# Norms between the later stages of a two-block transformer taken per block of 128 tokens, the products before them issued to match, and the first expert's selection built earlier

**Profiler page.** One profiled execution on the slowest core, in us unless ns is written; L12 is line 12 of the kernel. 1 busy time (PEld: TensorE's weight loads), 2 busy tenths in 40 slices (PEclk: granted clock), 3 DMA queues, 4 the chain that ended last, 5 costly groups with the idle time before them and its releaser, 6 DMA issues.

```text
span 2394.3 us, 38794 instructions
## 1 busy us (share of the span) xinstructions
PE 2210.5 (92%) x15310; PEld 2043.9 (85%) x15310; DVE 1563.7 (65%) x1739; ACT 1190.5 (50%) x1206; POOL 9.8 (0%) x22
## 2 busy tenths in 40 slices
PE   7999987799889879989986999999999999999997
PEld 6888787799888779989876999989898998989896
DVE  6774144444555454454645789878787888888787
ACT  2300023334336533433642667767676766667674
POOL 0000000000000000000000000000000000000000
PEclk9999898899989989999997999999999999999998
DMA  7243241355543245554323799989898898989894
GB/s 285 105 152 112 71 157 71 115 184 191 196 176 124 99 137 188 187 199 177 115 97 123 275 358 337 355 310 348 307 351 320 341 339 326 357 311 356 309 348 154
DMA packets 76345, 542.45 MB, mean 227 GB/s; under 512 B 9121, under 2 KB 9265, under 8 KB 11810
## 3 DMA queue, kind: packets, MB, share of 16 engines
q1 hardware_dynamic: 72128, 524.32, 59.2%
q0 software_dynamic: 2080, 10.40, 1.2%
q10 hardware_dynamic: 1986, 5.41, 0.6%
HBM read 539.05 MB, written 1.05 MB: 226 GB/s over the span
## 4 chain that ended last, share of the span: by engine, by line
PE 86%; DVE 6%; ACT 4%; issue 3%; ACTq 0%; DVEq 0%
PE psum L750 11%; PE psum L1071 10%; PE psum L1048 9%; PE psum L1051 9%; PE psum L1052 9%; PE psum L595 6%; PE psum L656 6%; PE psum L642 6%; PE psum L762 5%; PE psum L608 3%; PE psum L621 2%; PE psum L1015 1%; DVE w_l L1967 1%; PE psum L1060 1%; PE psum L585 1%
## 5 line engine op out<-in xcount | busy, mean ns | idle before, releaser
L1967 DVE TENSOR_TENSOR w_l<-ring,w_h 128x2048 fp32r<-128x2048 f32 x338 | 773.7, 2291 | 177.6 <-ACT w_h L1241 176.5
L1241 ACT ACTIVATE w_h<-ring 128x2048 fp32r<-128x2048 f32 x338 | 647.0, 1914 | 166.4 <-PE psum L1048 122.4
L1048 PE MATMUL psum<-w_h,xe_h 128*128 128x256 f32 x1792 | 520.1, 290 | 23.0 <-issue 20.6
L1051 PE MATMUL psum<-w_l,xe_h 128*128 128x256 f32 x1792 | 511.5, 285 | 0.0
L1052 PE MATMUL psum<-w_h,xe_l 128*128 128x256 f32 x1792 | 511.4, 285 | 0.0
L1048 PEld LDWEIGHTS psum<-w_h,xe_h 128*128 128x128 f32 x1792 | 347.6, 194 | 26.0 <-issue 23.1
L1051 PEld LDWEIGHTS psum<-w_l,xe_h 128*128 128x128 f32 x1792 | 347.9, 194 | 0.0
L1052 PEld LDWEIGHTS psum<-w_h,xe_l 128*128 128x128 f32 x1792 | 347.5, 194 | 0.0
L1650 DVE TENSOR_TENSOR wf_l<-ring,wf_h 128x2048 fp32r<-128x2048 f32 x66 | 151.3, 2292 | 168.2 <-ACT wf_h L1235 168.2
L1624 DVE TENSOR_TENSOR wp_l<-ring,wp_h 128x2048 fp32r<-128x2048 f32 x54 | 123.7, 2292 | 168.5 <-ACT wp_h L1253 168.5
L750 PE MATMUL psum<-xf_h,wf_h 128*128 128x256 f32 x704 | 201.4, 286 | 4.5 <-DVE xf_l L1642 2.4
(11 more groups left out here) (340 smaller groups left out, 3720.7 us busy)
## 6 DMA issues: line engine op xcount, KB each, us to landing
ring<-in_stream SPq DMA_DIRECT2D x499, 1024.0 KB, 4.9
big<-in_bc POOLq DMA_DIRECT2D x11, 512.0 KB, 5.0
big<-in_na_bias POOLq DMA_DIRECT2D x2, 2048.0 KB, 8.0
big<-in_mem ACTq DMA_DIRECT2D x1, 1024.0 KB, 8.5
h<-in_x SPq DMA_DIRECT2D x1, 1024.0 KB, 7.5
r_k<-in_sgu_ln ACTq DMA_DIRECT2D x1, 1024.0 KB, 22.3
big<-in_s_c ACTq DMA_DIRECT2D x1, 1024.0 KB, 30.0
out_dram<-ysum ACTq DMA_DIRECT2D x1, 1024.0 KB, 4.0
```

The lines of the kernel that those rows point to most:

```text
L1048: first = nc.tensor.matmul(out, xe_h[:, k, :], wh[:, k, :], start=(k == 0), stop=False)
L1051: nc.tensor.matmul(out, xe_h[:, k, :], wl[:, k, :], start=False, stop=False)
L1241: nc.scalar.activation(w_h[:, n % SPLITS, :], ring[:, n % SLOTS, :], ACT.Copy).then_inc(w_high, 1)
L1967: V.tensor_tensor(w_l[:, n % SPLITS, :], ring[:, n % SLOTS, :], w_h[:, n % SPLITS, :].bitcast(F32), ALU.subtract).then_inc(w_split, 1)
```

**Starting point.**

| what | value |
|---|---|
| median of three runs | 2394.29 us (2392.45 to 2394.78) |
| profiled execution | 2396.11 us, span 2394.3 us |
| mean granted TensorE clock | 0.957 |
| TensorE busy | 2210.5 us, 92% |
| VectorE busy | 1563.7 us, 65% |
| ScalarE busy | 1190.5 us, 50% |
| chain of waits, by engine | PE 86%, DVE 6%, ACT 4%, issue 3% |

**Computes.**

```python
# end of the first block
h = h + swiglu(rms_norm(h, ffn_norm_g), w_gate, w_up, w_down)      # D_FF = 2816
x = rms_norm(h, final_norm_g)
# second block
x = layer_norm_2(x, emb_ln_g, emb_ln_b)
for layer in range(2):
    m = mixer_block(x, w_in[layer], ..., w_out[layer])
    x = layer_norm_2(DEEPNORM_ALPHA * x + m, ln1_g[layer], ln1_b[layer])
    f = swiglu_2(x, ...) if layer == 0 else moe_swiglu(x, w_router, ...)
    x = layer_norm_2(DEEPNORM_ALPHA * x + f, ln2_g[layer], ln2_b[layer])

def moe_swiglu(x, w_router, w_gate, w_up, w_down):     # 8 experts, top 2
    logits = xt @ w_router
    top_vals, top_idx = lax.top_k(logits, TOP_K)
    top_w = jax.nn.softmax(top_vals, axis=-1)
    ...
    for e in range(N_EXPERTS):
        y = y + combine[:, e:e + 1] * swiglu_2(xt, w_gate[e], w_up[e], w_down[e])
```

**Patch.**

- The last two down products of both feed-forward layers are issued for block 0 first and then for block 1, and `down_done` counts each block of the last.
- The sums, the norms and the transposes are done per block. A block's norm has its own square root on ScalarE.
- In the mixers TensorE takes block 0 of the first two input products (`projb` 0 and 1) ahead of the transposes of block 1.
- The last of four output products has one unit for each block, and the statistics of columns 0 to 511 of `h` are taken while the third runs.
- The router takes block 0 before block 1 is transposed.
- At the end of a feed-forward layer the splits of two weight chunks of the next stage (`wp_part`, `wp_rest`) come behind the split of the last hidden activations, not between its parts.
- The feed-forward layers' banks follow the rotation, so that block 0's sums lie in the banks that the first transposes take.
- `pick` of the first expert is built as soon as the positions are there, and `move_xe(1)` comes ahead of the scaling of `ysum`.

```diff
...
@@ -179,15 +179,16 @@
     for m in range(2):
-        add(f"t_in{m}", 4)
-        add(f"projb{m}", 5)
+        u += [(f"t_in{m}", 0), (f"t_in{m}", 1), (f"projb{m}", 0), (f"projb{m}", 1), (f"t_in{m}", 2), (f"t_in{m}", 3)]
+        u += [(f"projb{m}", i) for i in range(2, 5)]
         add(f"qk{m}", 4)
...
         add(f"bsw{m}", 4)
-        add(f"out{m}", 4)
+        add(f"out{m}", 3)
+        add(f"last{m}", TB)
         add(f"t_mid{m}", 4)
...
@@ -474,6 +475,21 @@
+        def ff_bank(name, i):
+            return (UNIT_AT[({"ffn": "t_in0", "dense": "t_in1"}[name], 0)] + 2 + i) % BANKS
+        def acc_bank(name, b, c):
+            return (UNIT_AT[({"ffn": "t_in0", "dense": "t_in1"}[name], 0)] + (6 if b else 0) + c) % BANKS
+        def quarter(dst, u):
+            return dst[:, 4 * (u % 2):4 * (u % 2) + 4, (u // 2) * P:(u // 2 + 1) * P]
+        def in_fours(ap):
+            return ap.rearrange("p (k t) -> p k t", k=4)
         def halves(ap):
...
@@ -586,6 +602,16 @@
                     close_unit(last, (u0, u))
+            def block_transposes(u0, src, b):
+                for half in range(2):
+                    u = (u0, 2 * b + half)
+                    open_unit(pe, u)
+                    for k in range(4):
+                        last = nc.tensor.transpose(bank(u)[:, k * P:(k + 1) * P],
+                                                   src[:, b, (4 * half + k) * P:(4 * half + k + 1) * P], ident[:, :])
+                    close_unit(last, u)
...
@@ -646,18 +672,23 @@
+            def split_b_block(unit, chunk, b, at):
+                wh, wl = split_chunk(chunk)
+                for k in range(KD):
+                    for i, (x, w) in enumerate(((xf_h, wh), (xf_h, wl), (xf_l, wh))):
+                        last = nc.tensor.matmul(bank(unit)[:, at * 256:(at + 1) * 256],
+                                                x[:, k, b * P:(b + 1) * P], w[:, k, :],
+                                                start=(k == i == 0), stop=(k == KD - 1 and i == 2))
+                        if i == b == k == 0:
+                            release(last, chunk)
+                return last
             def split_b(unit, chunk):
                 open_unit(pe, unit)
-                wh, wl = split_chunk(chunk)
                 for b in range(TB):
-                    for k in range(KD):
-                        for i, (x, w) in enumerate(((xf_h, wh), (xf_h, wl), (xf_l, wh))):
-                            last = nc.tensor.matmul(bank(unit)[:, b * 256:(b + 1) * 256],
-                                                    x[:, k, b * P:(b + 1) * P], w[:, k, :],
-                                                    start=(k == i == 0), stop=(k == KD - 1 and i == 2))
-                            if i == b == k == 0:
-                                release(last, chunk)
+                    last = split_b_block(unit, chunk, b, b)
                 close_unit(last, unit)
...
@@ -747,25 +778,42 @@
                         for i, (w, x) in enumerate(((wh, xf_h), (wh, xf_l), (wl, xf_h))):
-                            last = nc.tensor.matmul(psum[:, b, j * TOK:(j + 1) * TOK], w[:, k, j * P:(j + 1) * P],
+                            last = nc.tensor.matmul(psum[:, ff_bank(name, b), j * TOK:(j + 1) * TOK],
+                                                    w[:, k, j * P:(j + 1) * P],
                                                     x[:, k, :], start=(k == i == 0), stop=(k == KD - 1 and i == 2))
...
-            def down(name, n, s, first, final):
+            def down_block(name, n, s, b):
                 wh, wl = split_weights(name, n, 2)
                 for k in range(2):
-                    for b in range(TB):
-                        for i, (x, w) in enumerate(((hf_h, wh), (hf_h, wl), (hf_l, wh))):
-                            for c in range(2):
-                                last = nc.tensor.matmul(psum[:, 4 + 2 * b + c, :], x[:, s % 2, k, b * P:(b + 1) * P],
-                                                        w[:, k, c * 512:(c + 1) * 512],
-                                                        start=(first and k == i == 0),
-                                                        stop=(final and k == 1 and i == 2), skip_group_check=True)
-                                if i == k == b == c == 0:
-                                    last.then_inc(chunk_used, 1)
+                    for i, (x, w) in enumerate(((hf_h, wh), (hf_h, wl), (hf_l, wh))):
+                        for c in range(2):
+                            last = nc.tensor.matmul(psum[:, acc_bank(name, b, c), :], x[:, s % 2, k, b * P:(b + 1) * P],
+                                                    w[:, k, c * 512:(c + 1) * 512],
+                                                    start=(s == k == i == 0),
+                                                    stop=(s == FF_STEPS - 1 and k == 1 and i == 2),
+                                                    skip_group_check=True)
+                            if i == k == b == c == 0:
+                                last.then_inc(chunk_used, 1)
+                return last
+            def down(name, n, s):
+                for b in range(TB):
+                    last = down_block(name, n, s, b)
                 last.then_inc(down_done, 1)
+            def last_downs(name, n):
+                f0 = ff0[name]
+                for b in range(TB):
+                    for s in (FF_STEPS - 2, FF_STEPS - 1):
+                        pe.wait_ge(hT_ready, f0 + s + 1)
+                        last = down_block(name, n + s - (FF_STEPS - 1), s, b)
+                    last.then_inc(down_done, 1)
...
@@ -782,8 +830,11 @@
                     if part == "down":
-                        pe.wait_ge(hT_ready, f0 + s + 1)
-                        down(name, n, s, s == 0, s == FF_STEPS - 1)
+                        if s < FF_STEPS - 2:
+                            pe.wait_ge(hT_ready, f0 + s + 1)
+                            down(name, n, s)
+                        if s == FF_STEPS - 1:
+                            last_downs(name, n)
                     else:
...
@@ -931,11 +982,18 @@
-                pe.wait_ge(acc_free, 1 + m)
-                pe.wait_ge(xn_ready, 4 + 2 * m)
-                transposes(f"t_in{m}", h)
-                evacuated(pe, (f"t_in{m}", 3))
-                for i in range(5):
+                for b in range(TB):
+                    pe.wait_ge(acc_free, 2 * m + b + 1)
+                    pe.wait_ge(xn_ready, 4 + 4 * m + b)
+                    block_transposes(f"t_in{m}", h, b)
+                    evacuated(pe, (f"t_in{m}", 2 * b + 1))
+                    for i in range(2):
+                        if b == 0:
+                            open_unit(pe, (f"projb{m}", i))
+                        last = split_b_block((f"projb{m}", i), ("k8", f"w_in_{m}", i), b, b)
+                        if b == TB - 1:
+                            close_unit(last, (f"projb{m}", i))
+                for i in range(2, 5):
                     split_b((f"projb{m}", i), ("k8", f"w_in_{m}", i))
...
@@ -974,18 +1032,25 @@
                 pe.wait_ge(m_split, 4 + 4 * (m + 1))
-                for i in range(4):
+                for i in range(3):
                     split_b((f"out{m}", i), ("k8", f"w_out_{m}", i))
-                pe.wait_ge(xn_ready, 5 + 2 * m)
-                transposes(f"t_mid{m}", h)
-                evacuated(pe, (f"t_mid{m}", 3))
+                for b in range(TB):
+                    open_unit(pe, (f"last{m}", b))
+                    close_unit(split_b_block((f"last{m}", b), ("k8", f"w_out_{m}", 3), b, 0), (f"last{m}", b))
                 if m == 0:
+                    for b in range(TB):
+                        pe.wait_ge(xn_ready, 6 + b)
+                        block_transposes("t_mid0", h, b)
+                    evacuated(pe, ("t_mid0", 3))
                     ffn("dense", UNIT_AT[("t_in1", 0)])
...
             for b in range(TB):
+                pe.wait_ge(xn_ready, 10 + b)
+                block_transposes("t_mid1", h, b)
+                evacuated(pe, ("t_mid1", 2 * b + 1))
                 for k in range(KD):
...
@@ -1157,6 +1222,17 @@
                 nc.scalar.activation(sd[:, :], ve[:, :], ACT.Sqrt).then_inc(std_ready, 1)
+            def std_block(b):
+                stds[0] += 1
+                act.wait_ge(var_ready, stds[0])
+                nc.scalar.activation(sd[:, b:b + 1], ve[:, b:b + 1], ACT.Sqrt).then_inc(std_ready, 1)
+            def copy_T_block(u0, dst, b):
+                for u in (2 * b, 2 * b + 1):
+                    take_unit(act, (u0, u))
+                    free_unit(nc.scalar.activation(quarter(dst, u), in_fours(bank((u0, u))), ACT.Copy), (u0, u))
...
@@ -1273,6 +1349,12 @@
+            def copy_xf_block(u0, b):
+                for u in (2 * b, 2 * b + 1):
+                    take_unit(act, (u0, u))
+                    nc.scalar.activation(quarter(xf_h, u), in_fours(bank((u0, u))), ACT.Copy).then_inc(xf_high, 1)
```

(154 more changed lines are left out.)

**Estimate beforehand.** The prediction took TensorE to bound the kernel. Gains of 7, 5, 5, 4 and 3.8 us, together about 25 us, less 4 us for the lower clock, gave 2373 us, with a range of 2366 to 2383 us.

**After the run.** About level: a run takes 0.43% less time than it did.

The changed kernel takes 2382.72 us (median of six runs, 2378.74 to 2386.81) beside 2393.37 us for the kernel before (six runs, 2391.37 to 2395.47). The ratio is 0.9957, with a 95% interval of 0.9944 to 0.997: faster by 10.3 us, between 7.2 and 13.4 us. The forecast was a gain of 21 us, to 2373 us.

What follows compares the result with a forecast made beforehand.

Steps and rivals of the forecast that it cites:

- the three places where a norm stands between two large products: Input products of mixers 0 and 1 and the dense layer's start: gains of 7, 5 and 5 us, 17 together.
- the lower clock: Shorter TensorE bursts between waits run partly at the lower clock: minus 4 us, an estimate.
- The two terms of the tail: Before the experts: 4 us gained at the router, 3.8 us from the first expert's pick coming earlier.
- the router's: At the router: 7 us gained, of which 4 remain because the first expert's two weight splits hold VectorE for 4.49 us.
- mixer 0's output to the dense layer: At the dense layer's start: only block 1's half chain follows the last output product, gaining 5 us.
- The input products of both mixers: After each feed-forward layer: input products start on block 0 while block 1 is normalised, gaining 7 and 5 us.
- block 1 ready 1.4 us earlier than both blocks were: After the first feed-forward layer: block 1 ready about 1.4 us earlier, with 5.8 us of input products already done.
- The strongest way to the other side: Both mixers' input products at half speed throughout, 29 us more each, ending near 2428 us; slower by over 0.2%: chance 0.02.

**Why the prediction was wrong.**

**What came of it.** The forecast was a gain of 21 us, to 2373 us, with a range of 2366 to 2383; measured were 10.3 us (ratio 0.9957, 0.9944 to 0.997), to 2382.72 us, at the edge of that range. The direction was right, and so was the mechanism: a block's norm under the other block's matmuls. The gain was half of the forecast, because the terms of the three places where a norm stands between two large products were too large: 13 us forecast for them, the lower clock taken off, and 4.7 us measured. The two terms of the tail, 7.8 us, came as 8.3.

**Main cause of the measured gain.** It lies in the last stretch before the experts. From mixer 1's branch products to the first gather the kernel before took 88.4 us and the changed one 80.1, 8.3 us less: 4.9 from the router, whose first block runs under the second block's norm, and 3.5 from the selection matrix built ahead of the tables. With only that part undone the stretch took 88.5 us again, and what the other three places gave was 5.5 us (3.1 to 7.7), 4.7 us by their traces. By whole times the undone part is worth 4.8 us, uncertain by nearly 4, so the 8.3 us rest on the traces. Both tail terms had been forecast well (4 and 3.8 us), the router's with the reason too: two weight splits of the first expert, 4.49 us, hold VectorE until 1287.54, and the logits had been there at 1284.9.

**The step that failed most: mixer 0's output to the dense layer, 5 us forecast, 0.1 measured.** The prediction said that only block 1's half chain would follow the last output product, and so left out what else VectorE does then. Block 0's product was ready at 856.6, but VectorE was in a weight split of 2.28 us until 859.2, also because the early statistics (1.29 us) had been put ahead of it. By then TensorE's last product was ending (859.4), and both blocks' norms came behind it. With that one split taken later the stretch fell by 2.1 us, from 37.8 to 35.7. Another 1.3 us is a spell at the lower clock inside the output products (192 of them in 24.6 us, 23.3 before). Most likely it is the one trace of the kernel before that is the exception, and the change has no part in it: that trace has the same spell at mixer 1's output (24.8 us), and the seven traces of changed and edited kernels have it at both outputs, but for one at mixer 0's (the kernel with one input product ahead, 23.3 us, whose stretch took 36.3 us). What brings the spell on is not shown. The rest, about 1.5 us, is a term too large: the doubled small steps, and the split of block 0's transposes (1.28 us) inside block 1's chain. That share is argued from the timeline, no run took it apart.

**The input products of both mixers, 7 and 5 us forecast, 3.7 and 1.0 measured.** Beside the lower clock, priced by itself, the prediction missed what half-done products hold. Two of them keep both weight buffers, so the third waits 1.6 us in each mixer for a split of 1.92 us on ScalarE and 2.30 us on VectorE that can't start before the first is whole. With only one product taken ahead those waits vanished, and mixer 1's stretch fell from 54.8 to 52.7 us with half of the early work given up; mixer 0's did not fall (59.2 us), as more of its products then ran at the lower clock. The 4.7 us measured, 4.1 for the clock and 3.2 for these waits make up the 12 us forecast.

In mixer 0 that sum comes out by luck. The prediction had block 1 ready 1.4 us earlier than both blocks were; it was ready 1.0 us later, because the square root's table load (1.3 us) moved into VectorE's chain and block 0's split (1.2 us) stands in it. Against that, the forecast did not count that only eight transposes, at the full clock, are left ahead of the products behind block 1: 2.7 us from the first of them to the next product, where it was 5.3 us from the end of the norms. The two errors, 2.4 and 2.6 us, cancel.

**The lower clock, 4 us forecast, 4.1 us measured.** This term held, though it was an estimate without a sum: about 18 products in mixer 0 and 26 in mixer 1 came 0.21 us apart behind TensorE's idle time. With TensorE kept busy there by 42 matmuls that nobody reads the products came 0.12 us apart, the stretches fell from 58.5 to 56.8 and from 54.8 to 52.4 us, and the kernel took 2379.96 us (ratio 0.9936). The Trainium skill, TensorE: Matmul & The Clock Gate, Part 1: The HAM clock gate, says that the gate is set by how busy the engine has been recently; the runs agree. The strongest way to the other side, both mixers' input products at half rate throughout, did not come: the rate was back up within the first 26 of the 48 early products. It had also been priced too high, at 29 us for each mixer: at 0.21 against 0.12 us apiece the 240 products would take 22 us more.

**What stays open.** The five stretches give 13.0 us and the ratio 10.3 (7.2 to 13.4). The expert stage took 1081.6 us in the one trace of the changed kernel, 0.9 more than before, and 1081.2 to 1082.4 in four edits of it; whether that belongs to the change is not shown.

**What to carry to other kernels.**

Before a norm is cut in two so that one half runs under matmuls, list what else the helping engine does in that window, and what the half-done matmuls hold: here a weight split of 2.3 us on VectorE took nearly half of one term of the sum, and two weight buffers held at once gave back 1.6 us of each early start. A serial chain of small steps ahead of a large stage, such as the tables here, is a cheap place: what the next stage doesn't read is moved behind what it does, and the 3.5 us were won as forecast. Sums over stretches between the same two events in both traces told apart effects of 1 to 2 us that whole times, which differ by 8 us from run to run, could not; but one trace is one execution, and a spell at the lower clock that it lacks by chance moved one of these stretches by 1.3 us.

**What was not expected of the hardware.**

What lies ahead of a loop in TensorE's instruction stream can cost time in every turn of it. In the kernel before and in the changed one each of six turns of the expert loop waits once, 20.6 and 20.8 us in all, for nothing that the profile shows. With 100 more transposes ahead of it each turn waited twice (21.6 and 21.1 us with them at the mixers, 20.8 and 20.8 at the start of the kernel), and the stage from the first gather to the end took 1111.1 and 1108.4 us in place of 1081.6. With 42 more matmuls it waited once. The instruction queue moved more with it: 139 packets in both kernels with 100 transposes, 132 in the six others. Lines of the pages of the changed kernel and of the one with 100 transposes at the start:

```profile
q8 instruction: 132, 2.16, 0.4%
```

```profile
q8 instruction: 139, 2.28, 0.4%
```

Seven packets more, of about 16 KB each (2.16 MB over 132), and the loop has six turns with the second wait. The Trainium skill, Runtime: NRT & Kernel Launch, Instruction fetch mechanics, says that instructions come in blocks of 16 KiB and that a branch to a block that is not at hand stalls the engine until it is fetched; the packets' size agrees, and so does a wait in every turn. That the wait is this fetch is argued from it, not shown: no run moved the loop by single steps. An edit ahead of such a loop can gain 4 us where it is made and lose 29 us where nothing was touched, as the 100 transposes at the mixers did.
